# Feed-forward and last norm factors applied behind their products, per-layer projection ahead of its gate

**Profiler page.** One profiled execution on the slowest core, in us unless ns is written; L12 is line 12 of the kernel. 1 busy time (PEld: TensorE's weight loads), 2 busy tenths in 40 slices (PEclk: granted clock), 3 DMA queues, 4 the chain that ended last, 5 costly groups with the idle time before them and its releaser, 6 DMA issues.

```text
span 1786.9 us, 22484 instructions
## 1 busy us (share of the span) xinstructions
PE 1603.9 (90%) x9114; PEld 1315.6 (74%) x9114; DVE 964.0 (54%) x1655; ACT 722.7 (40%) x1222; POOL 26.1 (1%) x39
## 2 busy tenths in 40 slices
PE   4799897998899999969987989989999998899997
PEld 1377574775488888737665879977878778899987
DVE  3742664448753333365574775657643446666545
ACT  4532343225432222444244444456533443544433
POOL 0000000000000000100000000000000000000000
PEclk9899996899999999989898989999988999899998
DMA  9421110123633223213122336544431113455542
GB/s 321 158 83 59 53 65 24 36 88 118 224 106 106 83 96 105 82 43 105 49 72 70 136 118 201 178 142 153 145 118 60 48 59 119 143 188 184 187 149 72
DMA packets 57783, 203.03 MB, mean 114 GB/s; under 512 B 6224, under 2 KB 9424, under 8 KB 57552
## 3 DMA queue, kind: packets, MB, share of 16 engines
q1 hardware_dynamic: 53472, 191.91, 32.7%
q0 software_dynamic: 1552, 5.94, 1.0%
q10 hardware_dynamic: 2656, 3.74, 0.6%
HBM read 200.52 MB, written 1.05 MB: 113 GB/s over the span
## 4 chain that ended last, share of the span: by engine, by line
PE 75%; DVE 15%; ACT 6%; issue 2%; DMA 1%; ACTq 1%; DVEq 0%
PE gemm_bank L338 14%; PE gemm_bank L339 14%; PE gemm_bank L340 14%; PE misc_bank L338 6%; PE misc_bank L340 6%; PE misc_bank L339 6%; DVE wlo L1211 4%; ACT whi L829 2%; PE misc_bank L686 1%; DMA raw<-in_stream 1%; PE misc_bank L699 1%; PE misc_bank L608 1%; PE misc_bank L601 1%; PE misc_bank L556 1%; PE misc_bank L525 1%
## 5 line engine op out<-in xcount | busy, mean ns | idle before, releaser
L1211 DVE TENSOR_TENSOR wlo<-raw,whi 128x1024 fp32r<-128x1024 f32 x364 | 441.0, 1227 | 229.4 <-ACT whi L829 227.4
L338 PE MATMUL gemm_bank<-hhi,wlo 128*128 128x256 f32 (+1 forms) x1328 | 443.1, 334 | 39.9 <-DVE hlo L1507 10.0
L339 PE MATMUL gemm_bank<-hlo,whi 128*128 128x256 f32 (+1 forms) x1328 | 428.2, 322 | 0.0
L340 PE MATMUL gemm_bank<-hhi,whi 128*128 128x256 f32 (+1 forms) x1328 | 427.0, 322 | 0.0
L829 ACT ACTIVATE whi<-raw 128x1024 fp32r<-128x1024 f32 x364 | 375.4, 1051 | 102.4 <-PE misc_bank L340 36.5
L338 PEld LDWEIGHTS gemm_bank<-hhi,wlo 128*128 128x128 f32 x1328 | 263.8, 199 | 73.8 <-issue 38.3
L339 PEld LDWEIGHTS gemm_bank<-hlo,whi 128*128 128x128 f32 x1328 | 264.2, 199 | 15.4 <-issue 0.7
L340 PEld LDWEIGHTS gemm_bank<-hhi,whi 128*128 128x128 f32 x1328 | 263.4, 198 | 16.1
L338 PE MATMUL misc_bank<-hhi,wlo 128*128 128x256 f32 (+1 forms) x560 | 180.7, 323 | 4.5 <-DVE hlo L1520 3.9
L339 PE MATMUL misc_bank<-hlo,whi 128*128 128x256 f32 (+1 forms) x560 | 179.7, 321 | 0.0
L340 PE MATMUL misc_bank<-hhi,whi 128*128 128x256 f32 (+1 forms) x560 | 179.7, 321 | 0.0
(11 more groups left out here) (314 smaller groups left out, 2139.3 us busy)
## 6 DMA issues: line engine op xcount, KB each, us to landing
raw<-in_stream SPq DMA_DIRECT2D x364, 512.0 KB, 3.5
const_b<-in_const_b POOLq DMA_DIRECT2D x1, 1100.0 KB, 9.7
x<-in_x ACTq DMA_DIRECT2D x1, 1024.0 KB, 17.0
x<-in_ctx ACTq DMA_DIRECT2D x1, 1024.0 KB, 19.3
y<-in_hy_decay POOLq DMA_DIRECT2D x2, 512.0 KB, 9.0
arena<-in_gm_ws POOLq DMA_DIRECT2D x2, 512.0 KB, 6.3
out<-x SPq DMA_DIRECT2D x2, 512.0 KB, 2.9
y<-in_hy_w POOLq DMA_DIRECT2D x2, 256.0 KB, 7.5
```

What stands on the lines that cost most here:

```text
L338: mm(out, w_lo, r_hi, start=first, stop=False)
L339: mm(out, w_hi, r_lo, start=False, stop=False)
L340: return mm(out, w_hi, r_hi, start=False, stop=last)
L1211: dve.tensor_tensor(self.wlo[:, t % SPLIT, :], self.raw[:, t % RAW, :], self.whi[:, t % SPLIT, :].bitcast(F32), ALU.subtract).then_inc(*se ...
```

**Timings so far.**

| what | value |
|---|---|
| median of three runs | 1788.38 us |
| profiled execution, its own time | 1788.38 us |
| its span in the trace | 1786.9 us |
| busy share of TensorE, VectorE, ScalarE | 90%, 54%, 40% |
| mean granted clock of TensorE | 0.942 |
| line 1281 starts in two successive pairs | 1605.31, 1611.07 us |
| last operation of VectorE starts | 1783.45 us |

**Reference program.**

```python
x = x + merged @ w_out
gate, up = split(rms_norm_2(x, g_ffn) @ w_ffn_in, 2)
x = x + (silu(gate) * up) @ w_ffn_out
ple_gate = sigmoid(rms_norm_2(x, g_ple) @ w_ple_gate)
x = x + ple_gate * (p @ w_ple_proj)

def rms_norm_2(x, g):
    return x * rsqrt(mean(x * x, axis=-1) + 1e-6) * g
```

**Modification.** The feed-forward norm: the matmuls read `x` times the gain, in halves, without the factor 1/rms of each token. Since that factor is the same for all features of a token, it is multiplied into each gate tile's sums on VectorE, and it multiplies the down projection's sums for the up part. The last norm: its factor is multiplied into the sums of the gate tiles. The tanh of a feed-forward gate moves from the up tile's step to the gate tile's step, and the lower half of a product from the end of the up tile's step to the next gate tile's step. The two tiles of the per-layer projection come ahead of the gate tiles and fill both halves of four banks; the output leaves in three parts in place of two. The diff, without the bank of the column sums and the order of tiles in memory:

```diff
         add("ffu", 2, f, TOK, 1)
     for f in range(FT):
         add("down", 2, f, TOK, 0)
+    for g in range(2):
+        add("pproj", 2, g, TOK, 0)
     for o in range(KT):
         add("pgate", 2, o, TOK, 1)
-    for g in range(2):
-        add("pproj", 2, g, TOK, 0)
     return tiles, extra
...
 class Kernel:
     SLOTS = [0, 1, 2, 3, 6, 7] + list(range(8, 16))
     SPREAD = (4, 5, 10, 11, 12, 13)
-    DORDER = (4, 0, 1, 2, 3, 5, 6, 7)
     def __init__(self, nc, ins, out):
         self.nc, self.ins, self.out = nc, ins, out
...
         self.sems, self.count, self.table, self.dry = {}, {}, {}, True
         self.steps = [(i, j, ab) for i in range(2) for j in range(4) for ab in range(2)]
         self.memory()
+
+        up, gate = self.tiles[self.first["ffu", 2]].use, self.tiles[self.first["pgate", 2]].use
+        self.sum_bank = {"g_ffn": self.M[(up + 2) % 4], "g_ple": self.G[(gate + 3) % 4]}
+        last = (gate + 3) % 4
+        self.DORDER = [last, 4, 5, 6, 7] + [o for o in range(4) if o != last]
...
     def pe_feature(self, T, bank, hi, lo, begun=None, col=0):
-        for k in range(KT):
+        at = TOK if T.kind in ("ffg", "ffu") else 0
+        tk = slice(at, at + T.n)
+        for i in range(KT):
+            k = i
             if begun:
+                k = self.DORDER[i] if T.kind == "pgate" else i
                 self.pe.wait_ge(*self.at(*begun, k))
             c = slice(col + k * P, col + (k + 1) * P)
-            m = self.three(bank[:, 0:T.n], hi[:, c], lo[:, c], self.hhi[:, k, 0:T.n], self.hlo[:, k, 0:T.n], k == 0, k == KT - 1)
+            m = self.three(bank[:, 0:T.n], hi[:, c], lo[:, c], self.hhi[:, k, tk], self.hlo[:, k, tk], i == 0, i == KT - 1)
         return m
     def pe_tiles(self, n):
...
                 m = self.three(b[0:2, :], self.chi[:, k, :], self.clo[:, k, :], hi[:, h * 512:(h + 1) * 512], lo[:, h * 512:(h + 1) * 512], k == 0, k == KT - 1)
         elif kind in ("k", "q", "hy", "gu", "gate", "zc", "head", "bgate", "wout", "wout2", "ffu", "pgate"):
             begun = {"k": ("h", T.l), "wout": ("merged", T.l), "zc": ("hn", "g_mix"), "wout2": ("merged", 2), "pgate": ("hn", "g_ple")}.get(kind)
+            if kind == "pgate" and j == 3:
+                pe.wait_ge(*self.at("rstd", "g_ple"))
             m = self.pe_feature(T, self.pe_bank(T.use), hi, lo, begun if lead else None)
         elif kind in ("v", "gv", "vm", "vsg"):
             ntt, width = T.n // P, 280 if kind == "vsg" else 512
...
         elif kind == "pproj":
             if j == 0:
                 pe.wait_ge(*self.at("ple_lo"))
-            else:
-                pe.wait_ge(*self.at("ple_mul", 3))
             for o in range(4):
+                if j == 0:
+                    pe.wait_ge(*self.at("down_r", 4 + o))
                 for k in range(2):
                     c = slice((o * 2 + k) * P, (o * 2 + k + 1) * P)
                     t = slice(k * TOK, (k + 1) * TOK)
-                    m = self.three(self.M[o][:, 0:TOK], hi[:, c], lo[:, c], self.ph[:, t], self.pl[:, t], k == 0, k == 1)
+                    m = self.three(self.M[o][:, j * TOK:(j + 1) * TOK], hi[:, c], lo[:, c], self.ph[:, t], self.pl[:, t], k == 0, k == 1)
         m.then_inc(*self.mark("tile_used", "used", T.t))
         if kind == "ada" and j[1] == KT - 1:
             b = self.pe_bank(self.extra["ada", T.l, j[0]])
...
         if T.use >= 4:
             self.pe.wait_ge(*self.at("evac", T.use - 4))
+        if T.j == 2:
+            self.pe.wait_ge(*self.at("rstd", "g_ffn"))
         return self.M[T.use % 4]
     def pe_sum(self, stage, k, n, first=None, last=None):
...
             self.pe_tiles(1)
             if o:
                 self.pe_sum("g_ffn", o - 1, TOK)
+        self.pe_tiles(1)
         self.pe_sum("g_ffn", KT - 1, TOK)
-        self.pe_tiles(2 * FT + FT)
-        for i in range(KT):
+        self.pe_tiles(2 * FT - 1 + FT)
+        self.pe_tiles(1)
+        for i in range(3):
             self.pe_sum("g_ple", i, TOK)
-        pe.wait_ge(*self.at("dacc", 7))
-        self.pe_tiles(KT)
-        self.pe_tiles(2)
+        self.pe_tiles(1)
+        for i in range(3, 7):
+            self.pe_sum("g_ple", i, TOK)
+        for o in range(4):
+            pe.wait_ge(*self.at("down_r", o))
+        self.pe_tiles(1)
+        self.pe_sum("g_ple", 7, TOK)
+        self.pe_tiles(KT - 1)
     def pe_cmp_turn(self, which):
         pe = self.pe
...
                 act.wait_ge(*self.at("pooled", "g_ffn", max(1, j - 2)))
             act.wait_ge(*self.at("evac", T.use))
             act.activation(self.tmp[:, j % 2, 0:TOK], self.x[:, j, 0:TOK], ACT.Square).then_inc(*self.mark("act_sq", "sq", "g_ffn", j))
-        elif kind == "ffu":
-            th = self.tmp[:, T.use % 2, 0:TOK]
-            act.wait_ge(*self.at("used", T.t - 1))
+            act.activation(self.hhi[:, j, TOK:ALL], self.x[:, j, 0:TOK], ACT.Copy, scale=self.c["g_ffn"][:, j:j + 1]).then_inc(*self.mark("act_half", "hn_hi", "g_ffn", j))
+        elif kind == "ffg":
+            if j == 0:
+                self.act_root("g_ffn", TOK)
+            act.wait_ge(*self.at("ffn_g", j))
             if j >= 2:
                 act.wait_ge(*self.at("ffn_lo", j - 2))
-            act.activation(th, self.M[T.use % 4][:, 0:TOK], ACT.Tanh, scale=0.5).then_inc(*self.mark("act_ffn", "ffn_tanh", j))
+            act.activation(self.tmp[:, T.use % 2, TOK:ALL], self.tmp[:, T.use % 2, 0:TOK], ACT.Tanh, scale=0.5).then_inc(*self.mark("act_ffn", "ffn_tanh", j))
+        elif kind == "ffu":
+            th = self.tmp[:, T.use % 2, TOK:ALL]
             act.wait_ge(*self.at("ffn_mul", j))
             act.activation(self.ah[:, j, :], th, ACT.Copy, scale=0.5).then_inc(*self.mark("act_ffn", "ffn_hi", j))
         elif kind == "pgate":
-            act.wait_ge(*self.at("used", T.t))
-            act.activation(self.y[:, j, 0:TOK], b[:, 0:TOK], ACT.Tanh, scale=0.5).then_inc(*self.mark("act_evac", "evac", T.use))
+            act.wait_ge(*self.at("evac", T.use))
+            act.activation(self.y[:, j, 0:TOK], self.y[:, j, 0:TOK], ACT.Tanh, scale=0.5).then_inc(*self.mark("act_ple", "ple_tanh", j))
     def act_filter(self, l):
         act, a = self.act, self.arena
...
                         act.activation(self.hhi[:, br * BT + j, TOK:ALL], Y[:, j, :], ACT.Copy).then_inc(*self.mark("act_half", "att_hi", j, br))
         self.act_tiles(8)
         self.act_tiles(KT)
-        self.act_root("g_ffn", TOK)
-        self.act_hn("g_ffn")
-        self.act_tiles(3 * FT)
-        for i, o in enumerate(self.DORDER):
-            act.wait_ge(*self.at("dacc", i))
-            self.act_sq("g_ple", i, TOK, self.x[:, o, 0:TOK]).then_inc(*self.mark("act_sq", "sq", "g_ple", i))
+        self.act_tiles(2 * FT)
         act.wait_ge(*self.landed("ple"))
         act.activation(self.ph, self.ple, ACT.Copy).then_inc(*self.mark("act_half", "ple_hi"))
+        self.act_tiles(FT)
+        self.act_tiles(2)
+        for i, o in enumerate(self.DORDER):
+            act.wait_ge(*self.at("dacc", o))
+            act.activation(self.hhi[:, o, 0:TOK], self.x[:, o, 0:TOK], ACT.Copy, scale=self.c["g_ple"][:, o:o + 1]).then_inc(*self.mark("act_half", "hn_hi", "g_ple", o))
+            self.act_sq("g_ple", i, TOK, self.x[:, o, 0:TOK]).then_inc(*self.mark("act_sq", "sq", "g_ple", i))
         self.act_root("g_ple", TOK)
-        self.act_hn("g_ple")
         self.act_tiles(KT)
-        self.act_tiles(2)
     def scalar_program(self):
         act, ins = self.act, self.ins
...
         elif kind == "wout2":
             dve.wait_ge(*self.at("used", T.t))
             dve.tensor_tensor(self.x[:, j, 0:TOK], self.x[:, j, 0:TOK], b[:, 0:TOK], ALU.add).then_inc(*self.mark("dve_evac", "evac", T.use))
+            if j:
+                self.dve_half("g_ffn", j - 1, TOK)
+        elif kind == "ffg":
+            if j == 0:
+                self.dve_rstd("g_ffn", TOK)
+            else:
+                self.dve_ffn_lo(j - 1)
+            dve.wait_ge(*self.at("used", T.t))
+            dve.tensor_tensor(self.tmp[:, T.use % 2, 0:TOK], self.M[T.use % 4][:, 0:TOK], self.tmp[:, 2, 0:TOK], ALU.mult).then_inc(*self.mark("dve_ffn", "ffn_g", j))
         elif kind == "ffu":
-            th = self.tmp[:, T.use % 2, 0:TOK]
+            gr, th = self.tmp[:, T.use % 2, 0:TOK], self.tmp[:, T.use % 2, TOK:ALL]
             dve.wait_ge(*self.at("ffn_tanh", j))
-            self.own(dve.scalar_tensor_tensor(th, th, 1.0, self.M[T.use % 4][:, 0:TOK], ALU.add, ALU.mult))
+            self.own(dve.scalar_tensor_tensor(th, th, 1.0, gr, ALU.add, ALU.mult))
             dve.wait_ge(*self.at("used", T.t))
-            dve.tensor_tensor(th, th, b[:, 0:TOK], ALU.mult).then_inc(*self.mark("dve_ffn", "ffn_mul", j))
-            dve.wait_ge(*self.at("ffn_hi", j))
-            dve.scalar_tensor_tensor(self.al[:, j, :], th, 0.5, self.ah[:, j, :].bitcast(F32), ALU.mult, ALU.subtract).then_inc(*self.mark("dve_evac", "evac", T.use))
-            self.also("ffn_lo", j)
```

(76 more changed lines are left out.)

**Estimate beforehand.** The prediction took alternating ScalarE and VectorE work in the feed-forward pairs, at about 6.8 us against TensorE's 5.76 us, to set the pace. A down projection 18 us later, less 6 us at the end, gave 12 us slower: 1800 us, range 1790 to 1808.

**After the run.** New time over old: 1.0069, so slower.

The changed kernel takes 1802.0 us, the median of 11 runs (1798.58 to 1806.59), against 1788.71 us before (11 runs, 1782.45 to 1794.65). The ratio is 1.0069, with a 95% interval of 1.0057 to 1.008: it is slower by 13.3 us. The profiled execution of the changed kernel took 1799.45 us itself, with a span of 1798.0 us.

A forecast was written before the change was run, and what follows sets the result against it.

The forecast's parts named there:

- TensorE sets the pace before, with 1.21 us of slack in the other engines: Feed-forward stage before the change: TensorE needs 5.76 us a pair, and ScalarE and VectorE wait 1.21 us for it.
- The ring of about 6.8 us: Feed-forward pairs: alternating conversions, products and tanh take about 6.8 us, 1.04 us over TensorE's need, some 23 us over 22 pairs.
- The down projection starts 18 us later: Start of the down projection: some 18 us later than before, from some 23 us lost in pairs and about 5 us gained.
- 5 us gained at the feed-forward norm: Ahead of the pairs: TensorE no longer waits for the whole norm; about 5 us left after slower output projection tiles.
- 0.33 us were put down: Output projection: its alternating steps were to grow by about 0.33 us a tile.
- Nothing further between there and the end of the down projection: Down projection: beyond its later start, the prediction gave no term for added time there.
- 6 us gained at the end: After the down projection: idle of 10.8 us filled and 3.0 us wait gone, part returning; 6 us taken off.
- The other side: Feed-forward pairs: 1.21 us of slack absorbs the extra operations, gains stay, about 1773 us; faster by over 0.5%: chance 0.10.
- the sum: Whole kernel: 18 - 6 = 12 us slower, 1800 us.

**Why the prediction was right, and where its terms were off.**

The prediction was 1800 us with a range of 1790 to 1808; measured were 1802.0 us. The main cause of the slowdown is a ring between ScalarE and VectorE in the feed-forward pairs. The change moved the gate's tanh and one product between the two weight conversions of a pair, so that each engine waits for the other twice in every pair: 6.78 us a pair against the 5.76 us that TensorE needs. With the conversions put together again, and every operation kept, the kernel took 1778.17 us against 1802.0: the order costs 24 us, more than the whole slowdown.

- **TensorE sets the pace before, with 1.21 us of slack in the other engines.** Right: before the change TensorE was busy for all of the 120 us from 1545 to 1665, and a pair took 5.76 us, 48 matmuls at 0.12 us. With the conversions together the added product went into the slack, and the pair stayed at 5.76 us.
- **The ring of about 6.8 us, from two conversions at 2.22 us, two handovers at 0.46 us and four short operations of 0.35 to 0.45 us.** The mechanism was right, and 6.78 us was measured. These terms add up to 6.76 to 7.16 us, so the 6.8 was their low end; the four short steps measured 0.33, 0.33, 0.33 and 0.46 us. With one more short product in it the pair went to 7.10 us, which shows that this ring set the pace. The page "PSUM — Partial Sum Buffer" of the Trainium skill says under "Engine vs sequencer instructions" that "ScalarE/VectorE/GpSimdE queues are strict FIFO". By that rule a ready conversion can't pass a waiting tanh, and the trace agrees: ScalarE sat idle for 1.96 us ahead of each tanh and started the next conversion only behind it.
- **The down projection starts 18 us later, after 5 us gained at the feed-forward norm.** Nearly right, counted from the first conversion of the output projection: 19.2 us, of which the front gained 4.6 us and the pairs lost 23.8 us. The output projection's tiles grew from 3.05 to 3.45 us each, a growth of 0.40 us where 0.33 us were put down.
- **Nothing further between there and the end of the down projection.** This step was missed. The longer ring lets TensorE wait 4.48 us ahead of the down projection, and its matmuls then run 0.21 us apart, at a granted clock of 0.51 (1.2 GHz), for 5.3 us: 2.3 us more. With the conversions together the idle time there was 0.63 us, and the down projection took 63.29 us, against 63.30 us before the change. The page "TensorE: Matmul & The Clock Gate" of the Trainium skill gives, under "Wait — 56ns, not 53.3ns?", columns by 1.2 GHz as the step of cold matmuls, which is the lower level here; worked out for 256 columns that is an estimate of 213 ns, and the trace agrees with its 0.21 us. For warm matmuls it gives columns by 2.4 GHz plus about 2.5 ns, an estimate of 109 ns, where the trace has 0.12 us with a new weight load ahead of each matmul, and there the measurement decides.
- **6 us gained at the end.** The mechanism was right, the size too small: 8.1 us by the traces. Where the end alone was changed, without the eight products by the factor, it was 9.7 us by the trace and 7.6 us by the medians. The 10.8 us from the first addition to the first gate matmul and the 3.0 us wait within the projection went; as forecast, part came back, 3.2 us ahead of the projection and 1.65 us in the gate tiles, which then came every 2.99 us. The 6 us had been set without a size for each of these, so no single one of them can be called the mis-sized one. One part that it left out is the last transfer: the end follows the last operation's start by 2.8 us in place of 3.5 us. The last output part is now one chunk, but no run changed that alone.
- **The other side, where the slack absorbs the added operations, at 1773 us.** It needed the ring not to form. With the conversions together it does not form, and the kernel then takes 1778.17 us.

The clock (2.3 us) and the pairs with the front (1.2 us) made it slower than the sum had it, the end 2.1 us faster, so that 12 us stood against 13.3. These errors partly cancelled, and that much of the closeness was luck.

**What to carry to other kernels.**

When two engines alternate on a stream, write the loop down as a ring: each handover and each operation between two handovers, once around, against what the pacing engine needs. The busy share says nothing of it (of a pair of 6.78 us VectorE was idle for 2.9 us and ScalarE for 4.0 us), and neither does the amount of work: the same operations cost 24 us in one order, and in the other the pairs took no longer than before the change. Put the steps that wait for no result of the other engine's evacuation, such as converting the next two tiles, side by side, so that they pipeline across the engines, and keep operations with a cross-engine wait out from between them.

**What the runs showed of the hardware that was not expected.**

The granted clock of the changed kernel fell to 0.51 after one wait of 4.48 us ahead of the down projection, while 39 marked waits of 0.2 to 0.3 us, nearly one per tile over 143 us, left it at 1.00. After the 1.53 us of idle time at the same place in the kernel before it did not fall. The length of a single wait does not tell the cases apart, though: in the changed kernel the clock was also at 0.50 from 1536 to 1538 us, behind waits of 1.76 and 0.41 us with only a few matmuls between them, and from 1758 to 1760 us, behind a wait of 3.22 us. In the feed-forward stage the loss by a starved TensorE so came in two sizes: the wait alone when it was spread over the tiles, and half as much again (2.3 us on 4.5 us) when it came at once.
